# Side work of an attention loop dealt out by due pair, smaller output-projection pieces, another load order, and a norm's squares on VectorE

**Trace summary.** How to read it: one execution, slowest core, us unless ns; L and a number is a source line. 1 busy time by engine, 2 the same in 40 slices (tenths; PEclk the granted TensorE clock), 3 DMA queues, 4 the chain that set the end, 5 groups by cost and what they waited for, 6 DMA issues and landing times.

```text
span 1979.9 us, 35974 instructions; the slowest of 8 cores (1972.6 to 1979.9 us)
## 1 busy us (share of the span) xinstructions
PE 1846.3 (93%) x12563; PEld 999.5 (50%) x12741; DVE 810.9 (41%) x1698; ACT 903.4 (46%) x1225; POOL 149.9 (8%) x176
## 2 busy tenths in 40 slices
PE   5797999999999987799999999899999999999997
PEld 3575555577655654544444444444444444444443
DVE  3583454455555654742222211323645122212145
ACT  3563788888878889612200112145653131011121
POOL 0000000000000000012200111012031211001100
PEclk7899999999999999999999999999999999999999
DMA  9324122000324001358830563233033886036512
GB/s 235 112 65 79 52 57 47 24 2 7 104 62 154 14 24 29 55 76 110 114 54 11 64 86 43 43 48 60 12 43 43 106 118 86 1 43 85 76 69 103
DMA packets 137054, 129.49 MB, mean 65 GB/s; under 512 B 9777, under 2 KB 116529, under 8 KB 136882
## 3 DMA queue, kind: packets, MB, share of 16 engines
q0 software_dynamic: 112544, 69.22, 26.6%
q1 hardware_dynamic: 24338, 57.96, 9.2%
HBM read 187.97 MB, written 8.39 MB: 99 GB/s over the span
## 4 chain that ended last, share of the span: by engine, by line
PE 80%; ACT 7%; issue 6%; DVE 5%; DMA 2%; DVEq 0%; ACTq 0%; SPq 0%
PE psum L1254 15%; PE psum L1256 15%; PE psum L1277 15%; PE psum L1023 9%; PE psum L982 5%; PE psum L1416 3%; PE psum L1408 3%; PE psum L871 2%; ACT arena L1006 2%; PE psum L787 2%; ACT arena L1004 2%; PE psum L1361 2%; ACT arena L1009 1%; PE psum L727 1%; PE psum L800 1%
## 5 line engine op out<-in xcount | busy, mean ns | idle before, releaser
L1254 PE MATMUL psum<-arena 128*128 128x512 bf16 x1378 | 330.8, 380 | 1.8 <-issue 0.2
L1260 ACT ACTIVATE arena<-psum 128x512 f32<-128x512 f32 x176 | 104.9, 597 | 498.5 <-PE psum L1254 485.3
L1256 PE MATMUL psum<-arena 128*128 128x512 bf16 x1382 | 329.9, 379 | 1.4
L1023 PE MATMUL psum<-arena 128*128 128x129 bf16 x4096 | 316.5, 222 | 4.9 <-DVE arena L1010 3.2
L1277 PE MATMUL psum<-arena 128*128 128x512 bf16 x1378 | 307.0, 381 | 1.7 <-issue 0.2
L1023 PEld LDWEIGHTS psum<-arena 128*128 128x128 bf16 x4096 | 250.8, 98 | 114.1 <-issue 79.2
L1261 DVE TENSOR_TENSOR arena<-psum,arena 128x512 bf16<-128x512 f32 x176 | 121.3, 691 | 453.7 <-PE psum L1256 439.1
L1004 ACT ACTIVATE arena<-psum 128x1024 bf16<-128x1024 f32 x244 | 243.4, 1024 | 63.7 <-PE psum L983 56.5
L982 PE MATMUL psum<-arena 64*128 64x512 bf16 x512 | 175.6, 383 | 49.5 <-ACT arena L1006 21.1
L1256 PEld LDWEIGHTS psum<-arena 128*128 128x128 bf16 x1408 | 137.7, 98 | 166.2
L1254 PEld LDWEIGHTS psum<-arena 128*128 128x128 bf16 x1408 | 137.9, 98 | 165.8 <-issue 1.4
(11 more groups left out here) (122 smaller groups left out, 1612.9 us busy)
## 6 DMA issues: line engine op xcount, KB each, us to landing
arena<-w POOLq DMA_DIRECT2D x88, 512.0 KB, 8.2
arena<-x SPq DMA_DIRECT2D x48, 512.0 KB, 7.3
arena<-w POOLq DMA_DIRECT2D x44, 256.0 KB, 9.8
arena<-dft SPq DMA_DIRECT2D x8, 1024.0 KB, 6.3
out<-arena SPq DMA_DIRECT2D x16, 512.0 KB, 2.7
arena<-wown SPq DMA_DIRECT2D x8, 576.0 KB, 4.4
arena<-wfo SPq DMA_DIRECT2D x8, 512.0 KB, 7.8
arena<-w_uv POOLq DMA_DIRECT2D x4, 1024.0 KB, 15.3
```

The costliest lines, as they stand in the source:

```text
L1023: return lambda: nc.tensor.matmul(psum[:, c0:c0 + 129], lhsT=P_[:, idx * 128:(idx + 1) * 128], rhs=Vp[h // 2][:, kt, h % 2, 0:129], start= ...
L1254: k.group("pe", [(lambda kk=kk: nc.tensor.matmul(bank(b1), lhsT=w13[sl][:, 0, kk, jj * 128:(jj + 1) * 128], rhs=hnT_[:, kk, ts], start=(kk ...
L1256: k.group("pe", [(lambda kk=kk: nc.tensor.matmul(bank(b3), lhsT=w13[sl][:, 1, kk, jj * 128:(jj + 1) * 128], rhs=hnT_[:, kk, ts], start=(kk ...
```

**Timings so far.**

| what | value |
|---|---|
| median of the runs | 1981.17 us (1979.89 to 1981.32) |
| the profiled execution | 1981.21 us |
| its span on the slowest core (core 6) | 1979.9 us; all cores 1972.6 to 1979.9 us |
| PE, ACT, DVE busy | 1846.3 us (93%), 903.4 us (46%), 810.9 us (41%) |
| chain that ended last | PE 80%, ACT 7%, issue 6%, DVE 5%, DMA 2% |

**Task.**

```python
z = h @ w_in                        # columns: Fourier 512 | q 512 | k 512 | v 512
f = fourier_mix(zf)                 # real part of a 2-D DFT over (positions, group channels)
p = softmax(logits + bias)          # 4 heads, two maps each, relative-position bias
a = p[:, :, 0] - lam * p[:, :, 1]
o = rms_norm(a @ v, subln_g) * (1 - lam_init)
h = h + concatenate([f, o]) @ w_out
h = h + swiglu(rms_norm(h, norm_ffn_g[0]), w1, w3, w2)
```

**Patch.** The list of side work is dealt out by `portion` in place of `pump`: an item with a due pair (125 for all that heads 2 and 3 need up to the values, 158 for keys and queries of head 3) goes in as many near-equal portions as its share of the pairs left to that due pair allows, at least 2.6 units each; an item without one goes whole. `pump` stays for `force_until` and behind the loop. A transpose of an epilogue goes ahead of both `av`, and another portion then follows behind them. The output projection goes in three pieces of 384, 384 and 256 columns a tile and part. Keys of head 3 now go before its queries. At the loop's start SP's order is table 0, `EBo`, `EB`, `rowt`, table 1, and the first of these is issued behind the setup of `fq`. The eight sums of squares of FFN 0 go to VectorE, one a pair, the Newton steps to the front of `mq`, and `one(t)` comes from 28 steps on.

```diff
+        def portions(it_):
+            if it_.get("due") is None:
+                return 1
+            U = units(it_) + sum(units(o) for o in fq if o.get("due") is not None and o["due"] <= it_["due"])
+            R = max(1, it_["due"] - fstate["cyc"])
+            u = units(it_)
+            return max(1, min(int(u * R / U + 1e-6), int(u / 2.6)))
+
+        def portion():
...
+                it_["b"] = 7
+                fstate["cur"], fstate["i"], fstate["p"] = it_, 0, portions(it_)
+                k.acquire("pe", reads=it_["rd"], writes=[bankB[7]])
+            it_ = fstate["cur"]
+            i, n_ = fstate["i"], len(it_["fns"])
+            m_ = -(-(n_ - i) // fstate["p"])
...
-        k.dma("sp", rowt[0:1], rowt_d, writes=[rowtB])
-        load_tab(0, 0)
-        load_tab(0, 1)
...
-        def op_item(t, half, part):
-            hs_ = slice(half * 512, (half + 1) * 512)
+        def op_item(t, piece, part):
+            c0, cn = ((0, 384), (384, 384), (768, 256))[piece]
+            hs_ = slice(c0, c0 + cn)
...
+        load_tab(0, 0)
         Pb = [view(165 + 2 * i, [128, 1024], BF16) for i in range(4)]
...
+        load_ebo(0, 2)
         load_eb(0)
-        load_ebo(0, 2)
+        k.dma("sp", rowt[0:1], rowt_d, writes=[rowtB])
+        load_tab(0, 1)
...
             for i in range(8):
-                at(g0 + 4 + 3 * i, lambda i=i: sumsq(st, i, hres[:, i, :], hB[i]))
+                at(g0 + 2 + 2 * i, lambda i=i: k.op("dve", lambda: nc.vector.scalar_tensor_tensor(out=junk, in0=hres[:, i, :], scalar=1.0, in1=hres[:, i, :], op0=ALU.mult, op1=ALU.mult, accum_out=st[0][:, i:i + 1]),
+                                                    reads=hB[i], writes=[st[4], junkAB]))
             box = {}
             def root():
-                box["Y"] = newton(st, 8, 1.0 / D, emit=lambda fn: mq.append(lambda: k.op("dve", fn, reads=[st[4]], writes=[st[4]])))
-            at(g0 + 30, root)
+                ops_ = []
+                box["Y"] = newton(st, 8, 1.0 / D, emit=lambda fn: ops_.append(lambda: k.op("dve", fn, reads=[st[4]], writes=[st[4]])))
+                mq[0:0] = ops_
+            at(g0 + 18, root)
...
             def one(t):
                 if t == 0:
-                    drain(1000)
+                    drain(12)
...
-                at(g0 + 46 + 6 * t, lambda t=t: one(t))
+                at(g0 + 28 + 6 * t, lambda t=t: one(t))
...
-            goal = 400.0 * c / 126 if c < 128 else 400.0 + 96.0 * (c - 128) / 31
-            n_ = 4 if c >= 160 or fstate["done"] < goal else 3
+            fstate["cyc"] = c
+            tr_ = fstate["cur"] is None and fq and fq[0].get("tr")
+            if tr_:
+                portion()
             if c % 16 == 0:
-                pump(5)
+                portion()
                 av(G)
             elif c % 16 == 15:
                 av(G - 1)
                 av(G)
-                pump(n_ - 2)
+                if not tr_:
+                    portion()
                 av(G + 1)
             else:
                 av(G - 1)
-                pump(n_)
+                if not tr_:
+                    portion()
                 av(G)
+                if tr_:
+                    portion()
```

More of the change, by code:

```diff
@@ L660, in build, with units @@
         fq = []
-        fstate = dict(cur=None, i=0, skip=0, done=0.0)
+        fstate = dict(cur=None, i=0, skip=0, p=0, cyc=0)
+        def units(it_):
+            return len(it_["fns"]) * it_.get("unit", 1.0)
+        def portions(it_):
[6 more added lines that the diff above has]
+        def portion():
+            while fstate["cur"] is None:
+                if fstate["skip"] > 0:
+                    fstate["skip"] -= 1
+                    return
+                if not fq:
+                    return
+                it_ = fq.pop(0)
+                if it_.get("pre") is not None:
+                    it_["pre"]()
+                if it_["load"] is not None:
+                    it_["load"]()
+                if not it_["fns"]:
+                    fstate["skip"] = it_.get("skip", 0)
+                    continue
+                it_["b"] = 7
[4 more added lines that the diff above has]
+            m_ = -(-(n_ - i) // fstate["p"])
+            fns = [(lambda f=f: f(7)) for f in it_["fns"][i:i + m_]]
+            fstate["i"] = i + m_
+            fstate["p"] -= 1
+            if fstate["i"] == n_:
+                k.group("pe", fns, reads=it_["rd"], writes=[bankB[7]], acquire=False)
+                fstate["cur"] = None
+                it_["fin"](7)
+            else:
+                for f in fns:
+                    f()
         def pump(n, flush=False, one=False):
@@ L687, in pump @@
                 n -= m_ * u_
-                fstate["done"] += m_ * u_
                 fstate["i"] = i + m_
@@ L739, in dft_item @@
                 fns.append(lambda b: nc.tensor.matmul(bank(b)[0:4, :], lhsT=rl2[0:1, 256:260], rhs=rowt[0:1, rr2, :], start=False, stop=True, skip_group_check=True))
-            return mm_item(fns, rd, lambda b: evac(fT[:, fi, osls[c]], bank(b), [bankB[b]], [fTB[fi]], eng="dve"))
+            it_ = mm_item(fns, rd, lambda b: evac(fT[:, fi, osls[c]], bank(b), [bankB[b]], [fTB[fi]], eng="dve"))
+            it_["due"] = 125
+            return it_
         def wait_item(n):
@@ L867, in build @@
         opdone = set()
-        def op_item(t, half, part):
-            hs_ = slice(half * 512, (half + 1) * 512)
-            fns = [(lambda b, kk=kk: nc.tensor.matmul(bank(b), lhsT=(fT if part == 0 else aT)[:, kk, t * 128:(t + 1) * 128],
+        def op_item(t, piece, part):
+            c0, cn = ((0, 384), (384, 384), (768, 256))[piece]
+            hs_ = slice(c0, c0 + cn)
+            hb_ = [hB[t][i] for i in range(2) if c0 < 512 * (i + 1) and 512 * i < c0 + cn]
+            fns = [(lambda b, kk=kk: nc.tensor.matmul(bank(b, cn), lhsT=(fT if part == 0 else aT)[:, kk, t * 128:(t + 1) * 128],
                                                       rhs=(w_of if part == 0 else w_oa)[:, kk, hs_], start=(kk == 0), stop=(kk == 3))) for kk in range(4)]
@@ L879, in fin @@
             def fin(b):
-                k.op("dve", lambda: nc.vector.tensor_tensor(out=hres[:, t, hs_], in0=bank(b), in1=hres[:, t, hs_], op=ALU.add),
-                     reads=[bankB[b]], writes=[hB[t][half]])
-                opdone.add((t, half, part))
+                k.op("dve", lambda: nc.vector.tensor_tensor(out=hres[:, t, hs_], in0=bank(b, cn), in1=hres[:, t, hs_], op=ALU.add),
+                     reads=[bankB[b]], writes=hb_)
+                opdone.add((t, piece, part))
             it_["fin"] = fin
             return it_
+        for j in range(8):
+            fq.append(kq_item(wk3, "k3", 3, KTh[3], lambda: KTB[3], j, None))
+        fq[-8]["pre"] = start_k3
         for j in range(4):
             fq.append(kq_item(wq3, "q3", 3, QTh[3], lambda: QTB[3], j, 0.125))
-        fq[-4]["pre"] = start_k3
-        for j in range(8):
-            fq.append(kq_item(wk3, "k3", 3, KTh[3], lambda: KTB[3], j, None))
+        fq[-4]["pre"] = start_q3
         fq.append(load_item(load_residual))
@@ L893, in build @@
         for t in range(16):
-            for half in range(2):
-                fq.append(op_item(t, half, 0))
+            for piece in range(3):
+                fq.append(op_item(t, piece, 0))
+        load_tab(0, 0)
         Pb = [view(165 + 2 * i, [128, 1024], BF16) for i in range(4)]
@@ L1068, in queue_tr @@
                 it_ = mm_item(fns, [a_tB, identB], None)
-                it_["unit"] = 0.3
+                it_["tr"] = True
                 def load():
@@ L1079, in queue_tr @@
                 if h == 3:
-                    its = [op_item(t, half, 1) for t in range(4 * qc, 4 * qc + 4) for half in range(2)]
+                    its = [op_item(t, half, 1) for t in range(4 * qc, 4 * qc + 4) for half in range(3)]
                     if qc == 1:
```

5 lines of the change are left out of this document (3 added, 2 removed).

**Effect.** The kernel now needs 0.9% less time.

The kernel after takes **1966.18 us** (median of 10 runs), the one before 1980.87 us in the same session. Three of the ten runs after and one of the ten before took over 2060 us, with the cores of one half of the chip at a lower granted clock; without them the medians are **1960.5 and 1980.6 us**, 20.1 apart, and the ratio is **0.991, interval 0.989 to 0.993**. The forecast was 1951.0, with 1937 to 1967 as its range: faster, as said, but by two thirds of the 30 us that were said. In the profiled execution (1971.5 us) TensorE of cores 2 and 3 works at a granted 0.81 from 100 to 190 us, where core 6 has 0.96; that is in the first stage, ahead of everything that the change touches, and brings these two cores to the loop some 12 us later than the others.

What follows compares the result with a forecast made beforehand. A pair was taken as bound by the round between TensorE and ScalarE, so only what stands above the line can be won. Terms -6 - 3 - 5.6 - 3 - 4 - 8.5 = -30 us against 1981.2 gave 1951 us, range 1937 to 1967.

Steps and rivals of the forecast that it cites:

- Loads at the start: Pairs 0 to 5: tables and bias table land earlier, so ScalarE's wait for EB goes; -6 us (-4 to -8).
- Behind the loop: Last values to FFN 0: all eight tiles done in the loop, FFN 0 begins at once; -8.5 us (-6 to -9).
- VectorE at the end: Last 39 pairs: VectorE gets squares, more pieces and scalings, 86 us of work, with some stalls; stretch 101 us.
- The rival with VectorE as the bound: Last 39 pairs: VectorE becomes the bound, 113 in place of 101, FFN 0 3 us later; 1966 us, chance 0.15.
- Three pieces: Pairs 163 to 215: three pieces a tile mean 46 units fewer there; -3 us (0 to -6).
- a unit costs a quarter of itself wherever it goes: Attention loop: 2.16 us a pair plus 0.063 us a side unit, up to about four in a pair.
- equal portions: Pairs 6 to 125: near-equal portions leave five, not 19, pairs with fewer than two units; -3 us (0 to -10).
- 19 pairs with fewer than two units, where TensorE runs ahead and then stands: Pairs 6 to 125: some 6.7 us above the line put down to these; five remain after, 3 to 5 us.
- equal portions pay after all: Rival: even portions run at about 2.2 us a pair for some 130 pairs; 14 us more, 1937 us, chance 0.15.
- the flush: Pairs 126 to 162: due pairs end the forced flushes at pairs 126 and 158; -5.6 us (-4 to -7).
- the keys of head 3 ahead of its queries: Head 3's keys before its queries: put at nothing, since both are done by pair 158.
- the last 39 pairs: Pairs 216 to 254: ScalarE loses eight squares, VectorE gains work and stalls; 101 against 104.9, -4 us, bounds 94 and 113.

Runs made afterwards that it cites:

- e1: The kernel before with only the new load order at the loop's start; pairs 0 to 5 took 18.3 in place of 23.9 us, median span 1976.0 us.
- e2: The kernel before with only FFN 0's preparation changed (squares on VectorE, Newton steps at the front, scalings from 28 steps on); median span 1965.8 us.
- e6: The changed kernel without the twelve drained instructions ahead of the first scaling; pairs 216 to 254 took 99.4 us, median span 1952.8 us.
- e8: The changed kernel with the output projection in two halves of 512 columns a tile again; median span 1958.0 us.
- e4: The changed kernel with the number of portions rounded to the nearest, not down; pairs 6 to 125 took 297.1 us, median span 1956.7 us.
- e7: The changed kernel with head 3's bias table ahead of the residual's loads on SP; this alone gives 1956.1 us, median span 1952.5 us.
- e3: The changed kernel with the old pacer, its goal and forced flushes, up to pair 159; median span 1953.6 us.
- e5: The changed kernel with the eight squares back on ScalarE; pairs 216 to 254 took 106.2 us, median span 1959.0 us.

**Why the prediction was right or wrong.**

**Right.** *Loads at the start* (-6, measured -5.1 to -6.3; e1 has it alone): the clock of the stretch is 0.83 in place of 0.75, ScalarE does not wait. *Behind the loop* (-8.5, measured -7.5 in the gap and -2.1 behind it; e2 has it alone): FFN 0 starts 0.1 us behind the last values. *VectorE at the end*: 86 us of work in the last 39 pairs were forecast, 80.1 are in the trace, with 0.55 us for a piece of 384 columns as assumed; the stretch was to take 101 and takes 102.3. The rival with VectorE as the bound, 113, did not come; that its 1966 us is the median of all ten runs is chance. *Three pieces* (-3 in 163 to 215): right in sign; measured -3.7 in the median and -5.0 on core 6, where the clock does not fall, 0.11 us for each of 46 units in place of 0.063. The 384-column pieces follow at 0.16 us a matmul (in e6 four in the 0.65 us to the next values), in proportion to the columns. The spacing of the Trainium skill (TensorE: Matmul & The Clock Gate, Back-to-back issue gap), 131 ns even for 512 columns, which the forecast set against the row, was not met here either.

**Wrong: "a unit costs a quarter of itself wherever it goes".** On this step rests the -3 us for equal portions; the stretch got 2.0 longer, on all cores alike. The line of 0.063 us a unit went through nine pairs with next to no units and pairs with three and four. The kernel before, core 6, first the nine pairs of the earlier trace rows, then the four of the earlier trace rows (columns as in the earlier trace rows):

```profile
765.40:784.88 19.48, 15.78 (x186) 10.39 (x186) 8.30 (x21) 18.21 (x20) 0.00 (x0) 1.00 0.05 15
410.68:420.37 9.69, 9.69 (x114) 7.64 (x113) 5.84 (x15) 7.76 (x9) 0.00 (x0) 1.00 0.01 2
```

In the nine, ScalarE is busy 18.21 of 19.48 us and TensorE 15.78; in the four, TensorE is busy all the time and ScalarE 7.76 of 9.69. The first go at ScalarE's pace, the second at TensorE's, and the slope between them is a mean over two regimes. In pairs 6 to 125, with 3.2 units a pair, five more units cost 2.0 us, fourteen 3.0; in 163 to 215 46 units fewer gave 5.0 (e8), 0.11 each.

The step built on the line, "19 pairs with fewer than two units, where TensorE runs ahead and then stands", did come, and won nothing. By the line these pairs and those behind them stand 5.4 us too high on core 6; after, 1.5 is left of it, and 0.2 in e4. But the other pairs of the stretch, most of them with three and four units, rise from 6.8 us above the line to 12.3, and 13.0 in e4: what the light pairs gave, the fuller ones took. What sets the length of those, beyond TensorE's 10 us of waits for ScalarE, is not settled here. The rival "equal portions pay after all", 14 us more, falls with it.

**Mis-sized: the flush.** -5.6 forecast, -3.4 measured, -5.8 with e7. The flushes went as said (pair 126 takes 2.42 us and pair 158 1.99 on core 6, from 4.27 and the 6.74 of the earlier trace rows); what the step missed is a load that moved with them. I followed the items that TensorE runs, not the one among them that only starts four loads on SP, and did not ask what stands behind those on the queue. It is the question that the working of the start did ask. And one thing that the forecast put at nothing, the keys of head 3 ahead of its queries, has a price: under the old pacer pair 158 falls to 3.05 us with it, and pairs 126 to 162 to 91.8 (e3).

**Mis-sized: the last 39 pairs.** -4 forecast from core 6's 104.9; measured -2.6 there and nothing in the median, whose stretch before was 102.2. The price of one core was taken for that of all: core 6 before had waited 1.62 us for the last `EB` and then worked at a granted 0.70 (804 to 808 us), which five of the cores did not. Two terms were nearly right: the drain cost 2.9 (e6; forecast about 3), the units that came in 4.2 (e8; forecast 3). The squares gave 3.9 on their own (e5), of the 10.7 us that ScalarE lost.

**Missing: the spread.** The sum was made for one core. After the change others take up to 6 us more than core 6, from the wait in pair 162 and the clock that falls with it; with that wait gone (e7) the cores are within 4 us of each other.

**What to carry to other kernels.**

Before costing an edit by a line through a few stretches, ask of each point which engine set its pace: a slope across two regimes prices neither, and the total work of a stretch (here TensorE's units) is a better price than the evenness of its portions. When a paced list is dealt out anew, follow every entry that starts a DMA as well as those that compute, past each queue it lands on. Make the sum for the slowest core that will be, not the slowest that was, and read two or three cores' rows where a wait on a transfer is near.

**What the hardware showed beyond what was expected.**

A wait of 4.28 us for a load leaves TensorE with 0.61 us of work in 4 us on core 5, and the next 8 us run at a granted 0.50 and 0.79: by an estimate from these two rows some 2.8 us of work are lost on top of the wait (4 x 0.50 + 4 x 0.21). The same 512 KB loads, issued in the same order on each core, left waits for `EB` of 0.9 to 4.3 us on seven of the eight. And a square of 128x1024 takes VectorE 1.22 us, no longer than the 1.10 + 0.24 of ScalarE; the move costs VectorE no more than it frees on ScalarE.
